# Reordered work in an eight-stage transformer kernel: the even mixer, the router logits, and the list of overflow tiles

**Profiler page.** The page is one execution under the profiler, slowest core; times in us unless marked ns, Lnnn a source line. Parts: engine busy times, 40 slices in busy tenths (PEclk is TensorE's granted clock), DMA queues, the critical chain, the costliest instruction groups (busy, mean ns, idle before and its releaser), DMA issues. The chain is left out here.

```text
span 2354.3 us, 29279 instructions
## 1 busy us (share of the span) xinstructions
PE 2210.3 (94%) x11084; PEld 1804.7 (77%) x11084; DVE 1819.5 (77%) x2179; ACT 1489.7 (63%) x1879; POOL 34.7 (1%) x53
## 2 busy tenths in 40 slices
PE   8889999899899997998999798999999999999996
PEld 6767888696678886866887567888888888888885
DVE  2578999655889997756553667888898888989897
ACT  3438888532488885533443454777787777877774
POOL 0000000000000000000000000000000000000000
PEclk9979999899799999999999898999999999999999
DMA  8269999544599986515661208998998989989892
GB/s 289 76 243 354 357 354 349 186 131 151 213 364 349 352 319 187 157 37 197 220 216 67 58 1 329 333 393 324 336 380 322 394 324 346 370 328 388 323 360 90
DMA packets 315296, 621.87 MB, mean 264 GB/s; under 512 B 13436, under 2 KB 108380, under 8 KB 315152
## 3 DMA queue, kind: packets, MB, share of 16 engines
q1 hardware_dynamic: 310848, 608.43, 72.3%
q0 software_dynamic: 3872, 11.28, 1.6%
q10 hardware_dynamic: 432, 0.23, 0.1%
HBM read 618.84 MB, written 1.06 MB: 263 GB/s over the span
## 5 line engine op out<-in xcount | busy, mean ns | idle before, releaser
L952 DVE TENSOR_TENSOR block_lo<-gu_raw,block_hi 128x1024 fp32r<-128x1024 f32 x396 | 468.7, 1221 | 56.6 <-ACT block_hi L864 49.7
L864 ACT CAST block_hi<-gu_raw 128x1024 fp32r<-128x1024 f32 x396 | 410.1, 1051 | 73.0 <-PE ps L759 39.1
L759 PE MATMUL ps<-block_hi,xe_hi 128*128 128x512 f32 x792 | 314.2, 397 | 0.6 <-DVE xe_lo L977 0.6
L759 PE MATMUL ps<-block_hi,xe_lo 128*128 128x512 f32 x792 | 309.7, 391 | 0.0
L759 PE MATMUL ps<-block_lo,xe_hi 128*128 128x512 f32 x792 | 309.2, 390 | 0.0
L1341 DVE TENSOR_TENSOR block_lo<-gu_raw,block_hi 128x1024 fp32r<-128x1024 f32 x256 | 298.6, 1219 | 9.2 <-ACT block_hi L1229 7.5
L952 DVE TENSOR_TENSOR block_lo<-dn_raw,block_hi 128x1024 fp32r<-128x1024 f32 x198 | 235.3, 1223 | 38.9 <-ACT block_hi L864 35.2
L1229 ACT CAST block_hi<-gu_raw 128x1024 fp32r<-128x1024 f32 x256 | 252.3, 1049 | 10.6 <-PE ps L1090 9.5
L864 ACT CAST block_hi<-dn_raw 128x1024 fp32r<-128x1024 f32 x198 | 203.8, 1049 | 39.3 <-PE ps L759 36.5
L1090 PE MATMUL ps<-block_hi,pair_x 128*128 128x512 f32 x512 | 205.5, 401 | 0.0
L1090 PE MATMUL ps<-block_lo,pair_x 128*128 128x512 f32 x512 | 202.2, 395 | 0.0
(11 more groups left out here) (447 smaller groups left out, 3956.3 us busy)
## 6 DMA issues: line engine op xcount, KB each, us to landing
gu_raw<-moe_w_gate SPq DMA_DIRECT2D x99, 1024.0 KB, 8.4
gu_raw<-moe_w_up SPq DMA_DIRECT2D x99, 1024.0 KB, 8.4
dn_raw<-moe_w_down SPq DMA_DIRECT2D x99, 1024.0 KB, 9.2
gu_raw<-w_gate SPq DMA_DIRECT2D x64, 1024.0 KB, 7.5
gu_raw<-w_up SPq DMA_DIRECT2D x64, 1024.0 KB, 7.5
dn_raw<-w_down SPq DMA_DIRECT2D x64, 1024.0 KB, 7.5
gu_raw<-even_w_in SPq DMA_DIRECT2D x12, 1024.0 KB, 11.0
gu_raw<-ffn_w_gate SPq DMA_DIRECT2D x11, 1024.0 KB, 5.5
```

The lines of the kernel that those rows point to most:

```text
L759: mm = pe.matmul(PS[:, part, :], (B.xehi, B.xelo)[pa][e % 2][:, k, :], (B.whi, B.wlo)[pw][:, b, (k % 2) * 512:(k % 2 + 1) * 512], start=(k ...
L864: nc.scalar.copy(B.whi[:, wide_buffer(ph, block), :], src).then_inc(s.dn_hi if block[2] == 2 else s.gu_hi, 1)
L952: nc.vector.tensor_tensor(B.wlo[:, b, :], wide_raw(ph, *block)[0], B.whi[:, b, :].bitcast(F32), SUB).then_inc(s.dn_lo if block[2] == 2 els ...
```

**Timings so far.**

| what | before |
|---|---|
| measured time | 2358.81 us (2358.53 to 2361.55) |
| profiled execution, its own time | 2356.7 us |
| its span in the trace | 2354.3 us |
| TensorE matmul busy | 2210.3 us (94%) |
| VectorE busy | 1819.5 us (77%) |
| ScalarE busy | 1489.7 us (63%) |
| HBM traffic | 263 GB/s over the span |

**Reference program.**

```python
# M0, E0, M1, E1: mixer, then 16 experts of width 512, two per token
scores = sigmoid(x @ router_w); sel = scores + router_b     # pick 1 of 4 groups, then its top 2
out += combine[:, e] * ((silu(x @ w_gate[e]) * (x @ w_up[e])) @ w_down[e])
# M2, the even mixer: gated linear attention (GLA) and differential attention
q_g, k_g, v_g, g_g, a_lr, q_d, k_d, v_d = split(x @ w_in)
log_a = log_sigmoid(a_lr @ gate_up + gate_bias) / 16        # forward and backward
b = cumsum(log_a)                                           # within chunks of 64
o_gla = rms_norm(gla(q_g, k_g, v_g, b)) * silu(g_g)         # o = (q e^b)(k e^-b)^T v + q e^b state
s = q_d @ k_d.T / 8 + bias[bucket]                          # 4 heads, 2 maps each
o_diff = rms_norm((softmax(s0) - lam * softmax(s1)) @ v_d)
x = layer_norm(ALPHA * x + concat(o_gla, o_diff) @ w_out)
# F: dense SwiGLU of width 2816; M3: latent attention; E2: 8 experts of width 2816, two per token
```

**Modification.** Four edits, all of order or of engine; what is computed stays. The router's logits product starts on each k-block of the turned x as it is made, and in the order in which the two engines make them. The list is made in the first expert's step, behind VectorE's blocks of the up weights, and ScalarE waits for it later. In M2 the decay is cut in two and moved behind piece 3, one quarter of piece 3 is made earlier on ScalarE, piece 4 is made ahead of the exponentials, the fourth head's scores go ahead of the GLA scores, and the GLA output is squared and summed by ScalarE straight from PSUM, with a square root of its own.

```diff
 def act_packed_phase(act, ph):
-        act.wait_ge(sem("routed"), ph.r + 1)
         act_pair_pickT(act, ph, 0, 3)
 ...
                 act_gate_or_up_out(act, ph, e, 1)
+            if e == 0:
+                act.wait_ge(sem("routed"), ph.r + 1)
 def dve_packed_phase(dve, ph):
         dve_router(dve, ph)
-        dve_list_overflow(dve, ph)
 ...
                 for kg in (2, 3):
                     dve_block(dve, ph, e, 1, kg)
+            if e == 0:
+                dve_list_overflow(dve, ph)
 def pe_router(pe, ph):
-        pe.wait_ge(s.xT_ready, ph.n_xT)
         for t in range(NT):
-            for k in range(KD):
+            for n, k in enumerate((0, 4, 1, 5, 2, 6, 3, 7)):
+                if t == 0:
+                    pe.wait_ge(sem("xT_act" if n % 2 == 0 else "xT_dve"), 4 * ph.r + n // 2 + 1)
                 mm = pe.matmul(...)
 def turn_x(n):   # act; dve likewise with xT_dve for k in 4..7
             for k in range(4):
-                ins = nc.scalar.activation(B.xT[:, k, :], turned(k), ACT.Identity,
-                                           scale=gain_column(0, k), bias=gain_column(1, k))
-            ins.then_inc(s.xT_ready, 1)
+                nc.scalar.activation(B.xT[:, k, :], turned(k), ACT.Identity, scale=gain_column(0, k),
+                                     bias=gain_column(1, k)).then_inc(sem("xT_act"), 1)
+            act_.wait_ge(sem("xT_act"), 4 * ph.r + 4)
+            act_.sem_inc(s.xT_ready, 1)
 def even_mixer(ph):   # pe
             pe_att(pe_, 0)
+            pe_scores(pe_, 3)
             pe_gla_scores(pe_, 0)
             pe_gla_scores(pe_, 1)
-            pe_scores(pe_, 3)
 # act
+            act_piece(act_, ph, 3, (0,))
             act_.wait_ge(ms("abs"), 1)
             SC.activation(e1[:], e1[:], ACT.Exp, scale=-1.0).then_inc(ms("logs"), 1)
             act_.wait_ge(ms("logs"), 2)
             SC.activation(e1[:], e1[:], ACT.Ln, bias=1.0).then_inc(ms("logs"), 1)
-            act_piece(act_, ph, 3)
+            act_piece(act_, ph, 3, (1, 2, 3))
             act_take(act_, ph, 2, lambda b0, b1: SC.mul(qdT[:, 0:2, :], two(b0), 0.125))
+            act_piece(act_, ph, 4)
             act_.wait_ge(ms("cum"), 1)
 ...
             SC.activation(la[:], bc[:], ACT.Exp, scale=-1.0).then_inc(ms("exps"), 1)
-            act_piece(act_, ph, 4)
 ...
             SC.activation(B.small[:, 152:153], ones[:, 0:1], ACT.Sqrt)
+            act_.wait_ge(ms("o"), 1)
+            for n in range(8):
+                ins = SC.activation(sqg[:, n // HG, n % HG * P:(n % HG + 1) * P], gla_out(n), ACT.Square,
+                                    accum_out=square[:, n:n + 1])
+            ins.then_inc(ms("gate"), 1)
+            act_.wait_ge(ms("gate"), 2)
+            SC.activation(square[:, 0:8], square[:, 0:8], ACT.Sqrt, scale=1.0 / P, bias=eps).then_inc(ms("rms"), 1)
             act_.wait_ge(ms("squares"), 1)
-            SC.activation(square, square, ACT.Sqrt).then_inc(ms("rms"), 1)
+            SC.activation(square[:, 8:16], square[:, 8:16], ACT.Sqrt, scale=1.0 / P, bias=eps).then_inc(ms("rms"), 1)
 # dve; dve_decay is cut behind the scans, its rest is dve_cumulate
-            dve_piece(dve_, ph, 3, (0, 1))
+            dve_piece(dve_, ph, 3)
+            dve_take(dve_, ph, 2, ...)
             dve_decay(dve_)
-            dve_piece(dve_, ph, 3, (2, 3))
-            dve_take(dve_, ph, 2, ...)
             dve_piece(dve_, ph, 4, (0, 1))
+            dve_cumulate(dve_)
+            dve_piece(dve_, ph, 4, (2, 3))
             dve_.wait_ge(ms("exps"), 1)
 ...
-            dve_piece(dve_, ph, 4, (2, 3))
 ...
             lk(V.tensor_tensor(heads8(sil), heads8(sil), ..., MUL))
-            dve_.wait_ge(ms("o"), 1)
-            for par in range(2):
-                ins = V.tensor_copy(og..., PS[:, par, :]...)
-            lk(ins)
-            lk(V.tensor_tensor(sqg[:], og[:], og[:], MUL))
-            lk(V.tensor_reduce(square[:, 0:8], heads8(sqg), X, ADD))
             dve_out(dve_, 2)
-            dve_out(dve_, 3)
-            V.tensor_scalar(square, square, 1.0 / P, 1e-6, MUL, ADD).then_inc(ms("squares"), 1)
             dve_.wait_ge(ms("rms"), 1)
-            lk(V.reciprocal(square, square))
+            lk(V.reciprocal(square[:, 0:8], square[:, 0:8]))
             for n in range(8):
-                ins = V.scalar_tensor_tensor(out=og[:, t, c], in0=og[:, t, c], ...)
+                ins = V.scalar_tensor_tensor(out=og[:, t, c], in0=gla_out(n), ...)
             ins.then_inc(ms("o_gla"), 1)
+            dve_out(dve_, 3)
+            dve_.sem_inc(ms("squares"), 1)
+            dve_.wait_ge(ms("rms"), 2)
+            lk(V.reciprocal(square[:, 8:16], square[:, 8:16]))
```

More of the change, by code:

```diff
@@ L1446, in pe_router @@
         E = ph.experts
-        pe.wait_ge(s.xT_ready, ph.n_xT)
         pe.wait_ge(sem("rw_in"), 16 * 2 * (ph.r + 1))
         for t in range(NT):
-            for k in range(KD):
+            for n, k in enumerate((0, 4, 1, 5, 2, 6, 3, 7)):
+                if t == 0:
+                    pe.wait_ge(sem("xT_act" if n % 2 == 0 else "xT_dve"), 4 * ph.r + n // 2 + 1)
                 mm = pe.matmul(PS[:, ph.lg_bank, t * E:(t + 1) * E], B.xT[:, k, t * P:(t + 1) * P], B.rw[:, k, 0:E],
-                               start=(k == 0), stop=(k == KD - 1))
+                               start=(n == 0), stop=(n == KD - 1), skip_group_check=True)
         mm.then_inc(sem("logits"), 1)
@@ L1925, in dve @@
                 ins = nc.vector.tensor_scalar(B.xT[:, k, :], turned(k), gain_column(0, k), gain_column(1, k), MUL, ADD)
-            ins.then_inc(s.xT_ready, 1)
-            if by_halves(ph):
+                if not by_halves(ph):
+                    ins.then_inc(sem("xT_dve"), 1)
+            if not by_halves(ph):
+                dve_.wait_ge(sem("xT_dve"), 4 * ph.r + 4)
+                dve_.sem_inc(s.xT_ready, 1)
+            else:
+                ins.then_inc(s.xT_ready, 1)
                 dve_.wait_ge(sem("xT_hi"), 4 * ph.v0 + 2)
@@ L2543, in even_mixer @@
         square = B.small[:, 128:144]
+        eps = B.small[:, 153:154]
         stat = [B.small[:, 48 + 16 * b:64 + 16 * b] for b in range(2)]
@@ L2655, in pe_gla_scores, with gla_out @@
             mm.then_inc(ms("a"), 1)
+        def gla_out(n):
+            t, h = n // HG, n % HG
+            return PS[:, h % 2, (2 * t + h // 2) * P:(2 * t + h // 2 + 1) * P]
         def pe_gla_out(pe_):
@@ L2836, in dve_mask @@
             ins.then_inc(ms("am"), 1)
+        ch = lambda ap: ap.rearrange("p q (c t) -> p (q c) t", t=CH)
         def dve_decay(dve_):
-            ch = lambda ap: ap.rearrange("p q (c t) -> p (q c) t", t=CH)
-            totb = tot[:].rearrange("p q c -> p (q c)").unsqueeze(2).to_broadcast([P, 4 * NC, CH])
-            back = slice(2, 4)
             dve_.wait_ge(ms("logs"), 3)
@@ L2850, in dve_decay, with dve_cumulate @@
             lk(ins)
+        def dve_cumulate(dve_):
+            back = slice(2, 4)
+            totb = tot[:].rearrange("p q c -> p (q c)").unsqueeze(2).to_broadcast([P, 4 * NC, CH])
             lk(V.tensor_copy(tot[:].rearrange("p q c -> p (q c)").unsqueeze(2), ch(bc[:])[:, :, CH - 1:CH]))
@@ L2872, in dve @@
             V.tensor_scalar(gains[:, 1, :], gains[:, 1, :], 1.0 - LAMBDA0, None, MUL)
+            V.memset(eps, 1e-6)
             for half in range(2):
@@ L2886, in dve @@
             V.tensor_tensor(e1[:], la[:], e2[:], MAX).then_inc(ms("abs"), 1)
-            dve_piece(dve_, ph, 3, (0, 1))
+            dve_piece(dve_, ph, 3)
+            dve_take(dve_, ph, 2, lambda b0, b1: V.tensor_scalar(qdT[:, 2:4, :], two(b1), 0.125, None, MUL))
             dve_decay(dve_)
-            dve_piece(dve_, ph, 3, (2, 3))
-            dve_take(dve_, ph, 2, lambda b0, b1: V.tensor_scalar(qdT[:, 2:4, :], two(b1), 0.125, None, MUL))
             dve_piece(dve_, ph, 4, (0, 1))
+            dve_cumulate(dve_)
+            dve_piece(dve_, ph, 4, (2, 3))
             dve_.wait_ge(ms("exps"), 1)
@@ L2923, in dve @@
             lk(V.tensor_tensor(heads8(sil), heads8(sil), gains[:, 0, :].unsqueeze(1).to_broadcast([P, 8, P]), MUL))
-            dve_.wait_ge(ms("o"), 1)
-            for par in range(2):
-                ins = V.tensor_copy(og[:].rearrange("p t (hq par d) -> p t hq par d", hq=2, par=2)[:, :, :, par, :],
-                                    PS[:, par, :].rearrange("p (t hq d) -> p t hq d", t=NT, hq=2))
-            lk(ins)
-            lk(V.tensor_tensor(sqg[:], og[:], og[:], MUL))
-            lk(V.tensor_reduce(square[:, 0:8], heads8(sqg), X, ADD))
             dve_out(dve_, 2)
-            dve_out(dve_, 3)
-            V.tensor_scalar(square, square, 1.0 / P, 1e-6, MUL, ADD).then_inc(ms("squares"), 1)
             dve_.wait_ge(ms("rms"), 1)
-            lk(V.reciprocal(square, square))
+            lk(V.reciprocal(square[:, 0:8], square[:, 0:8]))
             for n in range(8):
                 t, c = n // HG, slice(n % HG * P, (n % HG + 1) * P)
```

(6 more changed lines are left out.)

**Predicted.** The prediction took TensorE as the pace in M2, and TensorE, VectorE and DMA, all over 90% busy, in E0 and E1. M2's 7.7 us plus 2.8 us for E0 and E1 made 10.5 us, so 2348.3 us, range 2343 to 2354.

**Effect.** About level: a run takes 0.18% more time than it did.

| | before | after |
|---|---|---|
| measured, median of 12 runs | 2359.24 us (2355.39 to 2361.55) | 2363.93 us (2357.97 to 2366.64) |
| ratio, 95% interval | | 1.0018 (1.0010 to 1.0027) |
| profiled execution, its own time | 2356.7 us | 2358.93 us |
| its span | 2354.3 us | 2356.6 us |
| mean granted clock of TensorE | 0.963 | 0.959 |

Both profiled executions are among the quicker ones of their kernel, and the traces show 2.3 us of the 4.7 us. If the clock has two levels only, the mean clocks stand for (1 - 0.963) x 2354.3 x 2 = 174 us and (1 - 0.959) x 2356.6 x 2 = 193 us at half clock (1.2 instead of 2.4 GHz): some 19 us more.

What follows compares the result with a forecast made beforehand.

Steps and rivals of the forecast that it cites:

- the one stop that the change removes: Even mixer, middle of piece 3: TensorE stands still 4.19 us during VectorE's decay, then runs four groups at 1.06 instead of 0.64 us.
- Piece 3 made whole ahead of the decay: Even mixer: with all four quarters made first, TensorE's standstill and the slow groups behind it both go, about 5.9 us gained.
- The forecast's two terms: Even mixer, piece 3: 4.19 us of TensorE standing still, and another 1.5 us or so from four slow groups.
- The fourth head's scores ahead of the GLA scores: Even mixer: fourth score product fills part of TensorE's 3.44 us wait for the states, but awaits the third exponential; 1 us gained.
- The square sums on ScalarE: Even mixer's tail: VectorE's 3.8 us of copy, square and sum go, ScalarE's squares and table load take about 4 us; 0.8 us gained.
- M2 as a whole: The even mixer, where TensorE is taken as the pace: 7.7 us gained in all.
- The list inside the first expert's step: 64-token layers: without the list in front, the gathers and turns of the picks allow an earlier first expert product; 1.4 us each.
- E0: A 64-token layer: first expert product at about 158.6 instead of 160.54 without the list in front; 1.4 us gained.
- E1: The other 64-token layer with the list in front of it: 1.4 us gained, counted as in E0.
- An early one is kept: 64-token layers: with TensorE, VectorE and DMA all over 90% busy, an early start of the experts is kept; 1.4 us each.
- The earlier logits: Router logits of three layers: they give nothing, as VectorE's gain and bias work ends as late as the sigmoid does.
- The way named as the strongest to the slower side: E0, E1: list delays second expert's weight blocks by most of 6 us; even mixer gives half; about 2364 us; slower 0.02.

**Why the prediction was wrong.**

The forecast was 2348.3 us, a gain of 10.5 us; the change cost 4.7 us (2359.24 to 2363.93 us). The main cause is the clock of TensorE: the waits that the change makes or leaves let it fall to half, and what follows runs slower by more than the change saves. What shows it: useless matmuls were put into seven waits of TensorE (one in M2, three at the end of each of the two 64-token layers), in both kernels, and then the one before takes 2353.8 us and the changed one 2343.6 us, 10.2 us less. So some 15 us of the outcome (10.2 + 4.7) hang on those waits. The forecast priced the clock only at the one stop that the change removes, and had no term for the falls behind the waits that it makes or leaves.

- **Piece 3 made whole ahead of the decay: 5.9 us forecast, 5.9 us measured.** From the copy of the low-rank gates' input to the first row maximum (VectorE takes one for each of the four heads of the differential attention) M2 takes 58.2 us before and 52.3 us after. The exponentials behind piece 4 held up nothing on TensorE. The forecast's two terms, 4.19 us of standing still and 1.5 us of slow groups, add up to 5.7 us as written; from start to start of the groups the trace gives 5.9.
- **The fourth head's scores ahead of the GLA scores: 1 us of gain forecast, 4.9 us lost. This is the step that failed worst.** The forecast saw that these scores must wait for the third exponential, and put no price on the clock behind that wait. Between the first and the fourth row maximum there are 39.1 us before and 44.0 us after. TensorE now waits 2.16 us for the third exponential, and behind this wait its granted clock is 0.50 for 17 us, though it is busy all that time: a pair of score matmuls takes 1.22 instead of 0.70 us, the GLA scores 5.13 us instead of 2.82. With the wait filled the same order takes 38.1 us, which is the 1 us of the forecast; the move alone in the kernel before makes M2 4.8 us longer and the kernel 2362.8 us; with the move alone put back the changed kernel takes 2359.9 us.
- **The square sums on ScalarE: 0.8 us of gain forecast, 0.4 to 0.7 us lost.** Where the order of the scores is the same on both sides, the turn of the differential heads' output (its transposition on TensorE) does start 0.7 to 1.6 us sooner behind the fourth row maximum. But TensorE now waits 3.00 instead of 1.01 us ahead of this turn, the turn takes 1.97 instead of 1.09 us, and from it to the end of M2 it is 1.4 to 2.0 us longer. From the fourth row maximum to the end of M2 that makes 51.4 us before against 52.1 in the changed kernel with the scores put back, and 51.5 against 51.8 with the waits filled in both. The forecast counted only up to the start of this turn.
- **M2 as a whole: 7.7 us forecast, 1.7 measured,** and 6.4 between the two kernels with the waits filled. Of the 1.7 us, 2.3 lie in the opening of M2, which the change leaves alone.
- **The list inside the first expert's step: 1.4 us in each layer forecast, 0.6 to 1.2 us in E0 and 0.5 to 2.3 us in E1 measured at the 14th expert, and nothing of it left in the time.** The first expert product of E0 did come 2.08 us sooner (1.9 forecast). "An early one is kept" held up to the 14th of 16 experts and failed behind it: at the end of the layer TensorE waits 1.9, 2.67 and 2.57 us, and how long it then runs at half clock differs from one layer to the next of the same kernel. In E0 of the changed kernel the 1.2 us were kept to the end (334.7 against 335.9 us). In E1 the 14th expert came 2.3 us sooner and the end 3.3 us later: the last three experts took 40.4 us at clock 0.83, against 35.0 us at 1.00 before. With these waits filled they take 34.9 to 35.2 us at 1.00 in both layers of both kernels. But it is not shown that the list's new place lowered the clock. With the list alone moved in the kernel before, the end of E0 took 42.2 us at 0.80 instead of 39.2 at 0.86 and that of E1 34.9 us (2363.9 us in all); with the list alone put back in the changed kernel, the end of E1 still took 38.8 us at 0.86, and the kernel, at 2363.6 us, was no faster. The forecast read the busy shares of the full stage, all over 90%, as if they held to its end.
- **The earlier logits: nothing forecast, nothing seen.** With the list back in front of the first expert of the changed kernel, the 14th expert of E1 comes 296.5 us into the stage, as before. They were not run alone.
- The way named as the strongest to the slower side, late weight blocks for the second expert and M2 held up by late exponentials, gave about the right time (2364 us) for wrong reasons, which is luck. The list delays the first expert's output in E0 by 0.4 us, the second's comes 1.3 us sooner, and TensorE does not wait for the exponentials of the GLA.

The Trainium skill, "TensorE: Matmul & The Clock Gate", section "What's actually happening", says that half rate is the resting state of this clock and that activity lifts it. The trace agrees that there are two levels (a granted clock of 0.50 in one stretch of M2 and 1.00 in another; a pair of score matmuls takes 1.22 or 0.70 us). But through the 17 us in M2 TensorE was busy without a break and the clock was not lifted, and there the measurement decides.

What stays open: the kernel before has a wait of 3.44 us at the same place in M2, and the clock falls there too, but it rises again within the 8.9 us behind it (0.81 on average), during the same kinds of products. Why the shorter wait ahead of the scores costs more than the longer one ahead of the GLA scores was not settled. Nor was what moves the clock at the ends of E0 and E1: each kernel was seen there in one profiled execution, and nothing was varied on purpose but the filling. And M0, F and M3, which the change leaves alone in their work, differ between the profiled executions of the eight kernels by up to 4.5 us (M0 127.4 to 131.9, F 202.1 to 204.6, M3 123.5 to 126.1), so that a difference of 1 or 2 us in a single stage says little.

**What to carry to other kernels.**

Ahead of a reordering on TensorE, list its waits before and after, and give every new wait a price at half clock: here 2.16 us of waiting ahead of light matmuls cost 5 us. A reordering that saves on paper and not on the chip may only lack filler: matmuls without a use, in waits that are there anyway and in a bank that is free, turned a loss of 4.7 us into a gain of 15.6 us (2359.2 to 2343.6) (the same filling without the change gave 5.4 us). And where a stage ends in waits, time won at its start need not reach its end; look at the tail's clock by itself.

**What was not expected of the hardware.**

- The clock stayed at 0.50 through 17.0 us in which TensorE was busy all the time, with 64-row score products, small GLA products and turns, while score products and turns, started at full clock, kept it (6.0 of 6.0 us busy at 1.00 in M2 before), and in before the clock even rose again during such products, from 0.50 to 0.86 from one stretch of 2 us to the next.
- The same three waits of 1.9 to 2.7 us cost nothing in one layer of the kernel before (its last three experts, 114 matmul records, took 34.99 us at clock 1.00) and 4.3 us in another layer of the same kernel (39.24 us at 0.86); in the changed kernel they cost 5.4 us in one layer (40.43 us at 0.83).
- Filling them was worth 5.4 us to the kernel before as well (2359.2 to 2353.8; 7.5 us against the 2361.3 us of the runs beside it), though the filler adds work.
